# ScalarE scales rows of the second expert table two ticks ahead of their sum, in place of one

**Profile.** The page is one execution under the profiler, slowest core; times in us unless marked ns, Lnnn a source line. Parts: engine busy times, 40 slices in busy tenths (PEclk is TensorE's granted clock), DMA queues, the critical chain, the costliest instruction groups (busy, mean ns, idle before and its releaser), DMA issues.

```text
span 3645.5 us, 47919 instructions
## 1 busy us (share of the span) xinstructions
PE 2941.6 (81%) x17640; PEld 2390.5 (66%) x17640; DVE 2411.8 (66%) x5805; ACT 1667.0 (46%) x2038; POOL 2020.2 (55%) x2084
## 2 busy tenths in 40 slices
PE   8788598898989599788888689888899768586867
PEld 7566476677767487556777567667777556454545
DVE  2553869776567886767656985677757778646542
ACT  2230244545544444544644444555544555434544
POOL 0000556655665665755665654665666677657763
PEclk9778798877989699878899599988899778567878
DMA  5112999988999999998999999998999999989996
GB/s 190 36 55 99 354 361 360 404 317 322 391 409 410 392 384 369 409 339 323 382 410 411 405 347 362 369 367 321 377 410 410 410 409 407 409 322 409 410 411 253
DMA packets 331067, 1270.18 MB, mean 348 GB/s; under 512 B 38336, under 2 KB 39616, under 8 KB 313808
## 3 DMA queue, kind: packets, MB, share of 16 engines
q0 software_dynamic: 299520, 1090.65, 77.2%
q1 hardware_dynamic: 31312, 176.47, 12.4%
HBM read 1259.53 MB, written 7.44 MB: 348 GB/s over the span
## 4 chain that ended last, share of the span: by engine, by line
PE 46%; DMA 19%; DVE 15%; ACT 6%; POOL 5%; issue 4%; DVEq 4%; ACTq 0%; SPq 0%; POOLq 0%
PE A L545 14%; DMA GU<-in_utab,IDX 13%; PE Y L841 12%; DMA GV<-in_vtab,IDX 6%; DVE GU L1847 4%; PE A L578 3%; ACT GV L1285 3%; PE D L762 3%; PE A L822 3%; POOL GU L1008 3%; POOL GV L1008 3%; PE A L738 2%; PE D L597 2%; PE D L870 2%; DVE R L1488 1%
## 5 line engine op out<-in xcount | busy, mean ns | idle before, releaser
L841 PE MATMUL Y<-C,GV 128*128 128x128 f32 x8192 | 1316.0, 319 | 471.8 <-ACT GV L1285 451.1
L841 PEld LDWEIGHTS Y<-C,GV 128*128 128x128 f32 x8192 | 1116.9, 165 | 677.6 <-ACT GV L1285 583.0
L1847 DVE SCALAR_TENSOR_TENSOR GU<-GU,XP 128x1024 f32<-128x1024 f32 x1024 | 1231.4, 1214 | 482.3 <-DMA GU<-in_utab,IDX 478.2
L1008 POOL DMA_INDIRECT GU<-in_utab,IDX x1024 | 1001.9, 978 | 987.7 <-DVE GU L1847 374.7
L1285 ACT ACTIVATE GV<-GV,WGT 128x1024 f32<-128x1024 f32 x1024 | 1146.0, 1141 | 606.7 <-DMA GV<-in_vtab,IDX 583.7
L1008 POOL DMA_INDIRECT GV<-in_vtab,IDX x1024 | 987.4, 964 | 582.4 <-PE Y L841 332.0
L545 PE MATMUL A<-XT,WR 128*128 128x264 f32 (+1 forms) x2496 | 594.4, 395 | 17.5 <-ACT R L1251 8.8
L545 PEld LDWEIGHTS A<-XT,WR 128*128 128x128 f32 x2496 | 482.0, 198 | 93.7 <-issue 10.5
L762 PE MATMUL D<-WR,R 96*128 96x256 f32 (+3 forms) x800 | 185.0, 389 | 1.6 <-DVE R L1578 1.6
L762 PEld LDWEIGHTS D<-WR,R 96*128 96x128 f32 (+3 forms) x800 | 137.5, 175 | 39.3 <-DVE R L1578 2.4
L822 PE MATMUL A<-WR,XT 128*128 128x256 f32 (+1 forms) x640 | 158.7, 405 | 0.7 <-ACT XT L1047 0.7
(11 more groups left out here) (207 smaller groups left out, 2617.4 us busy)
## 6 DMA issues: line engine op xcount, KB each, us to landing
WR<-in_wstream SPq DMA_DIRECT2D x96, 1024.0 KB, 8.0
WR<-in_wstream SPq DMA_DIRECT2D x36, 1280.0 KB, 9.1
GU<-in_utab,IDX POOLq DMA_INDIRECT x1024, 10.5
GV<-in_vtab,IDX POOLq DMA_INDIRECT x1024, 10.4
R<-in_lnp SPq DMA_DIRECT2D x14, 512.0 KB, 8.6
SS<-in_st_in SPq DMA_DIRECT2D x12, 384.0 KB, 6.5
out_st_s<-SS SPq DMA_DIRECT2D x12, 384.0 KB, 6.4
WR<-in_wstream SPq DMA_DIRECT2D x16, 256.0 KB, 7.4
```

What stands on the lines that cost most here:

```text
L841: last = nc.tensor.matmul(Y[:, c], row[:, c], ident, start=(j == 0 and k % 4 == 0), stop=(j == SLOTS - 1 and k % 4 == 3), is_transpose=True)
L1008: pool.indirect_dma_start(ring[:, i % places, :], None, table, bass.IndirectOffsetOnAxis(ap=idx, axis=0)).then_inc(fetched[i % places], 16)
L1847: nc.vector.scalar_tensor_tensor(out=u, in0=u, scalar=1.0, in1=XP[:, :], op0=ALU.mult, op1=ALU.mult, accum_out=SCORE[:, j % 32:j % 32 + 1]) \
```

**Timings so far.**

| what | value |
|---|---|
| time, median of 3 runs | 3642.42 us (3637.7 to 3644.32) |
| profiled execution: its own time | 3647.32 us |
| profiled execution: span | 3645.5 us |
| granted TensorE clock, mean | 0.843 |
| TensorE matmuls busy | 2941.6 us (81%) |
| VectorE busy | 2411.8 us (66%) |
| GpSimd busy | 2020.2 us (55%) |
| ScalarE busy | 1667.0 us (46%) |
| bytes moved by DMA | 1270.18 MB, mean 348 GB/s |
| ScalarE idle before L1285 until the DMA of its block | 583.7 us, 372 times |

**Task.**

```python
def expert_block(args):
    xc, ec, gc = args
    act = jax.nn.gelu(jnp.einsum('thkd,td->thk', u_tab[ec], xc), approximate=False)
    return jnp.einsum('thk,thkd->td', gc * act, v_tab[ec])
...
x = layer_norm(ALPHA * x + mix, ln1_g[i], ln1_b[i])
x = layer_norm(ALPHA * x + peer_ffn(x, peer_w_q[i], peer_subkeys[i], peer_u[i], peer_v[i]),
               ln2_g[i], ln2_b[i])
```

**Modification.** One constant changes. In tick t ScalarE scales the block that TensorE adds in tick t+2, where it was the one of tick t+1. Nothing else in the program differs.

```diff
 RU, RV = 6, 8
 LAG = 24
-AHEAD = 1
+AHEAD = 2
```

**After the run.** The kernel now needs 1.3% less time.

The kernel got faster: 3593.73 us (median of 4 runs, 3590.03 to 3595.64) against 3643.37 us for the kernel before (4 runs), a ratio of 0.9865 with a 95% interval of 0.9852 to 0.9878. The profiled executions differ by as much: 3645.5 and 3593.2 us of span.

The account below looks back on a forecast made before the run. The limit was taken to alternate between a DMA ceiling of 405 to 411 GB/s and mixer stretches. Savings of 48 x 0.64 us, 31 us, were halved to about 15 us, with no work added: 3628 us, range 3600 to 3655.

Parts of the forecast that it names:

- at a DMA rate of some 410 GB/s the lead can't matter: In slices at the DMA ceiling, ScalarE's lead in ticks gains nothing, since the sum waits for a block only just landed.
- Its reading of the rates: About half the slices after the start move some 405 to 411 GB/s; the others, with mixer work, 317 to 390.
- TensorE's 451.1 us of waits for the scaling: Most of TensorE's 451.1 us behind the scaling waits for just-landed blocks, since ScalarE itself stood 583.7 us for the gather.
- the 0.64 us wait between two sums: In mixer stretches, two ticks of lead scale the block during ScalarE's 2.30 us wait, so TensorE's 0.64 us wait goes.
- 48 such waits of 0.64 us: Half of about 96 scalings, from 3% of the last chain (109 us), are of the kind shown: 31 us.
- half of what is saved: Part of the 31 us runs into the DMA ceiling, as rings lie between the stages; about 15 us is kept.
- a way to the other side: Late gathers hold up the mixer: 40 of 372 waits passing on half their mean 1.57 us cost 31 us; about 3670 us.

**Why it was faster, and by more than forecast.**

The main cause: ScalarE works its queue in order, and in the stretches with mixer work a scaling whose block had already landed stood behind ScalarE's other work, most of it mixer work that was itself waiting for another engine, mostly TensorE. In the first 704 of 1024 blocks TensorE waited 131 times, 143.4 us in all, for a scaling that ScalarE reached straight from other work and not from a wait for a gather; with two ticks of lead 14 such waits were left, 25.6 us. Where the trace tells the landing of the block (100 of the 131), it had landed in 94 cases. In 89 of the 131 ScalarE had stood for TensorE between the two scalings, in 15 for VectorE, and in 27 (34.6 us) it had only been busy. The whole gain arose there: block 704 was summed 52.6 us earlier and the last block 53.8 us earlier.

The Trainium skill ("TensorE: Matmul & The Clock Gate", the table at its head) calls ScalarE's queue strict first-in, first-out. The trace agrees: in the kernel before, the gathers of two blocks had landed at 1745.75 and 1748.30 us, ScalarE stood idle for 2.30 us up to 1755.06 us for a product of TensorE's that it had to move out, and both scalings came behind that, from 1755.34 us on.

That it depends on the place in the queue was shown by a run. With the scaling moved to the head of the tick at one tick of lead, which is the same queue order as two ticks of lead with the scaling behind the mixer work, the kernel took 3634.74 us (ratio 0.9979, interval 0.9962 to 0.9996) and 120 of the 131 waits were left. So the extra lead alone gives 6 us (1 to 14), and standing ahead of the mixer work the remaining 43 us or so. Passing the gelus and softmax exponentials at the head of the tick gave no more than those 6 us: of the 25 waits with one of them between the scalings 18 (32.1 us) were left in that run, and 6 (16.2 us) with two ticks of lead.

Point by point:

- The forecast held that at a DMA rate of some 410 GB/s the lead can't matter. The outcome bears it out. With two ticks of lead in the last third alone the kernel took 3643.36 us, a ratio of 1.0003, though 21 us of TensorE's waits behind ScalarE's own work went there (36.8 to 15.7). With the change, the stretch from block 704's sum to the last block's took 889.1 us before and 888.0 us after, with the DMA engines busy throughout. Its reading of the rates was too round: 15 of the 36 slices after the start moved 405 GB/s or more, not half, and others reached 391 to 404. That most of TensorE's 451.1 us of waits for the scaling are passed-on waits for a gather is right, but by less than it sounds: 267.0 us.
- It held that in mixer stretches the 0.64 us wait between two sums goes. Right: the two sums run as one piece of 1.91 us, and from one product to the next it is 5.20 us, where the starts of the two products in the trace before, 1751.40 and 1757.45 us, lie 6.05 us apart.
- It counted 48 such waits of 0.64 us, 31 us in all. This is the step that failed. It took the number from the scaling's 3% of the last chain, 96 instructions, and halved it, and took the price from one example. There were 131 in the first 704 blocks (158 over the whole kernel), 1.09 us each on average: the number was 2.7 times too small and the price 1.7 times. The example was an ordinary one, as half of the waits are of 0.65 us or less, but long ones draw the mean up. A gelu or an exponential stood between the scalings in 25 of the waits, with 47.3 us. The longest, 8.48 us at block 523, behind an exponential and a gelu for which ScalarE stood 6.6 and 2.7 us, is of the kind that two ticks don't remove: it is 8.11 us at block 524 afterwards.
- It kept half of what is saved. About right in size: 117.8 us of such waits went and 52.6 us came out, 45%. The reason that it gave, the DMA ceiling, is a part: up to block 704, 50.5 us came back as waits for gathers (84.9 to 135.4 us). Another 44.1 us came back as other idle time of TensorE, the largest parts waits for VectorE in the mixer (L597 from 50.6 to 67.5 us, L642 from 24.0 to 31.6 us). So TensorE's idle time fell by 23.5 us only, and 29.2 us came from its busy time, which the forecast did not have: two sums without a stop between them take 1.91 us, and 1.04 and 1.09 us with it. That the half comes out is in part luck. With the number and price as measured, 131 x 1.09 us and a half kept, the forecast would have been 71 us, too much instead of too little, since not every wait goes.
- It named a way to the other side: a late gather now also holds up the mixer, and the kernel could end at 3670 us. Whatever this cost was less than the gain at two ticks, and it seems to come through at three: with three ticks of lead the kernel took 3605.27 us (ratio 0.9917), slower than with two (0.9865), and ScalarE stood 860.1 us for gathers before its scalings, against 792.7 us with two ticks and 583.7 us with one. Up to block 704 TensorE's waits for scalings fell by 36.2 us against two ticks and its other idle time, most of it for mixer results, rose by 39.7 us. That this follows from ScalarE standing for the third block fits the rows, but no run took that wait away alone, and 8.7 of the 12.2 us that were lost there are busy time of TensorE whose rise stays open.

How little is left was measured by leaving the scaling out, so that TensorE adds each block without its weights as soon as it has landed: 3585.1 us, a ratio of 0.9862 that can't be told from the change's 0.9865. As far as the intervals tell, which leave some 12 us open, two ticks of lead win back nearly all that the scaling cost.

**What to carry to other kernels.**

If an engine serves a bottleneck engine and also does work that waits on that same engine, look at where the service stands in its queue. What counted here was to put it ahead of the waiting work; a longer lead behind that work gave 6 us here of 49.6. Count such waits over the whole trace instead of sizing them by a share of the last chain or by one example: here that was 131 waits of 1.09 us, not 48 of 0.64. And try a longer lead before taking it: here one tick more gave some 14 of the 49.6 us back (35.4 us less than before were left).

**What the runs showed of the hardware.**

One number may serve elsewhere: over five of the 40 slices of the profile in a row (the 30th to the 34th), in the last third, the rate held 403 to 410 GB/s whether the lead was one tick, two or three or the scaling was left out.
